# Token tiles one behind the other around each normalisation, and GpSimd for g and b

**Trace summary.** One profiled execution on the slowest core, in us unless ns is written; L12 is line 12 of the kernel. 1 busy time (PEld: TensorE's weight loads), 2 busy tenths in 40 slices (PEclk: granted clock), 3 DMA queues, 4 the chain that ended last, 5 costly groups with the idle time before them and its releaser, 6 DMA issues.

```text
span 2407.8 us, 30138 instructions
## 1 busy us (share of the span) xinstructions
PE 2271.3 (94%) x10384; PEld 1882.3 (78%) x10384; DVE 1727.3 (72%) x1899; ACT 1105.3 (46%) x1374; POOL 203.1 (8%) x388
## 2 busy tenths in 40 slices
PE   3689999989999999999989999998999999999996
PEld 2577887868888888888867888876888888888885
DVE  6889888877777766767868777786666555555566
ACT  2235643356435435435444554435643543543542
POOL 2211111101001001000000000100000000000000
PEclk9789999989999999999989999998999999999998
DMA  9987988958888888887866877885677666666563
GB/s 352 388 291 282 315 319 323 340 181 283 289 280 292 290 279 290 282 278 271 311 212 208 272 249 268 286 285 185 215 240 238 210 212 211 215 203 195 181 218 112
DMA packets 174668, 623.13 MB, mean 259 GB/s; under 512 B 19664, under 2 KB 20432, under 8 KB 174032
## 3 DMA queue, kind: packets, MB, share of 16 engines
q1 hardware_dynamic: 114064, 407.50, 49.2%
q0 software_dynamic: 55296, 201.35, 25.0%
q10 hardware_dynamic: 5184, 12.59, 1.7%
HBM read 619.27 MB, written 2.10 MB: 258 GB/s over the span
## 4 chain that ended last, share of the span: by engine, by line
PE 85%; DVE 9%; issue 3%; ACT 2%; DMA 1%; ACTq 0%; SPq 0%; DVEq 0%; POOLq 0%
PE bank L1119 27%; PE bank L1121 27%; PE bank L1120 26%; DVE mod_acc L696 4%; PE bank L1168 2%; PE bank L1143 1%; DVE w_lo L681 1%; ACT w_hi L413 1%; ACT utmp L430 1%; DVE xt L798 1%; PE bank L1152 0%; DMA Z<-w_mod_dram 0%; DVE xt L801 0%; DMA lnc<-ln_cols_dram 0%; DMA raw<-w_out_dram 0%
## 5 line engine op out<-in xcount | busy, mean ns | idle before, releaser
L681 DVE TENSOR_TENSOR w_lo<-raw,w_hi 128x1024 fp32r<-128x1024 f32 x768 | 937.7, 1224 | 595.2 <-ACT w_hi L413 593.0
L413 ACT ACTIVATE w_hi<-raw 128x1024 fp32r<-128x1024 f32 x768 | 811.9, 1059 | 1140.7 <-PE bank L1121 1015.7
L1119 PE MATMUL bank<-w_hi,u_hi 128*128 128x512 f32 x1792 | 717.5, 400 | 5.7 <-DVE u_lo L739 5.7
L1121 PE MATMUL bank<-w_lo,u_hi 128*128 128x512 f32 x1792 | 702.9, 392 | 0.0
L1120 PE MATMUL bank<-w_hi,u_lo 128*128 128x512 f32 x1792 | 702.2, 392 | 0.0
L1119 PE MATMUL bank<-w_hi,m_hi 128*128 128x512 f32 x1280 | 501.1, 391 | 4.5 <-DVE m_lo L739 3.3
L1121 PE MATMUL bank<-w_lo,m_hi 128*128 128x512 f32 x1280 | 498.9, 390 | 0.0
L1120 PE MATMUL bank<-w_hi,m_lo 128*128 128x512 f32 x1280 | 498.7, 390 | 0.0
L1119 PEld LDWEIGHTS bank<-w_hi,u_hi 128*128 128x128 f32 x1792 | 340.2, 190 | 76.6 <-DVE u_lo L739 7.3
L1121 PEld LDWEIGHTS bank<-w_lo,u_hi 128*128 128x128 f32 x1792 | 339.2, 189 | 72.6
L1120 PEld LDWEIGHTS bank<-w_hi,u_lo 128*128 128x128 f32 x1792 | 340.2, 190 | 69.9 <-issue 1.4
(11 more groups left out here) (107 smaller groups left out, 933.7 us busy)
## 6 DMA issues: line engine op xcount, KB each, us to landing
raw<-w_ff_dram SPq DMA_DIRECT2D x512, 512.0 KB, 3.9
mod_raw<-w_mod_dram POOLq DMA_DIRECT2D x320, 512.0 KB, 5.4
raw<-w_in_dram SPq DMA_DIRECT2D x192, 512.0 KB, 5.1
Z<-w_mod_dram POOLq DMA_DIRECT2D x64, 512.0 KB, 8.9
raw<-w_out_dram SPq DMA_DIRECT2D x64, 512.0 KB, 5.6
gate<-b_rows_dram ACTq DMA_DIRECT2D x4, 1024.0 KB, 4.7
Z<-ln_g_dram ACTq DMA_DIRECT2D x16, 256.0 KB, 7.0
Z<-ln_b_dram ACTq DMA_DIRECT2D x16, 256.0 KB, 9.3
```

The costliest lines, as they stand in the source:

```text
L413: nc.scalar.activation(w_hi[:, j % AHEAD, :], raw[:, j % RAW, :], ACT.Copy).then_inc(hi_ready, 1)
L681: nc.vector.tensor_tensor(w_lo[:, j % AHEAD, :], raw[:, j % RAW, :], w_hi[:, j % AHEAD, :].bitcast(F32), ALU.subtract).then_inc(lo_ready, 1)
L1119: nc.tensor.matmul(o, hi[:, k, tok], wh, start=(k == 0), stop=False)
L1121: ins = nc.tensor.matmul(o, hi[:, k, tok], wl, start=False, stop=(k == KC - 1))
```

**Timings so far.**

| | before |
|---|---|
| median of 3 runs | 2409.71 us |
| profiled execution, its own time | 2409.49 us |
| its span | 2407.8 us |
| PE busy | 2271.3 us (94%) |
| DVE busy | 1727.3 us (72%) |
| ACT busy | 1105.3 us (46%) |
| POOL busy | 203.1 us (8%) |
| chain that ended last | PE 85%, DVE 9%, issue 3%, ACT 2% |
| mean granted TensorE clock | 0.978 |

**Task.**

```python
def _layer_norm(x, g, b):
    mu = jnp.mean(x, axis=-1, keepdims=True)
    var = jnp.mean(jnp.square(x - mu), axis=-1, keepdims=True)
    return (x - mu) * lax.rsqrt(var + LN_EPS) * g + b

for l in range(DEPTH):                                   # 2 layers, x is (1, 256, 2048) f32
    sh1, sc1, g1, sh2, sc2, g2 = split(silu(c) @ w_mod[l] + b_mod[l])
    u = x * (1 + sc1) + sh1
    q, k, v, gate_b, gate_c, h_in = split(u @ w_in[l])   # 2048 -> 6144
    attn = dilated_mixture(rotary(q), rotary(k), v)      # 8 heads of 128
    conv = gate_b * causal_short_conv(gate_c * h_in, conv_w[l])
    mixed = group_rms_norm(concat([attn, conv]), mix_norm_g[l])
    x = _layer_norm(ALPHA * x + (1 + g1) * (mixed @ w_out[l]), ln1_g[l], ln1_b[l])
    u = x * (1 + sc2) + sh2
    ff = square(relu(u @ w_ff1[l])) @ w_ff2[l]           # 2048 -> 8192 -> 2048
    x = _layer_norm(ALPHA * x + (1 + g2) * ff, ln2_g[l], ln2_b[l])
```

**Patch.** In the last unit before a normalisation TensorE runs the last four groups for tile 0 alone and then for tile 1. The residual, the statistics and the normalisation are made for tile 0 and then for tile 1, with slices s = 0 on ScalarE, s = 1 on VectorE, s = 2 and 3 on GpSimd. The transposes are made for one tile and one 512-column slice at a time, in the order `NORM_ORDER`, and the next unit's first four groups also run one tile after the other. Multiplying by g and adding b is GpSimd's, for three of the eight slices in the tail. `acc` is zeroed in the third MLP unit, not after the first. The stores at the end are eight in place of four.

Not shown: the semaphores and waits that go with it, `fill_job` and `fill_low` for one tile and slice, and the loops that call the new functions. `ahead(unit, j)` prepares the weights of the group four further on.

```diff
+NORM_ORDER = [(0, 0), (0, 1), (1, 0), (1, 1), (0, 2), (1, 2), (0, 3), (1, 3)]
+EARLY = GROUPS - AHEAD
+POOL_LAST = [(0, 1), (0, 2), (1, 3)]
...
+            def normalise(fill):
+                for t in range(T):
+                    pool.wait_ge(norm_ready, 2 * (fill - 1) + t + 1)
+                    for s in (2, 3):
+                        sl = xt[:, t, s * NCOL:(s + 1) * NCOL]
+                        nc.gpsimd.tensor_scalar(sl, sl, rst[:, t:t + 1], nmu[:, t:t + 1], ALU.mult,
+                                                ALU.add).then_inc(xhat_pool, 1)
+            def gain(fill, s, tiles=range(T)):
+                pool.wait_ge(gb_in[s], 32 * fill)
+                if fill < 2 * DEPTH:
+                    wait_job(pool, JOB[("fill", fill)] + NORM_ORDER.index((T - 1, s)))
+                for t in tiles:
+                    wait_xhat(pool, fill, t, s)
+                sl = slice(s * NCOL, (s + 1) * NCOL)
+                for a, op in enumerate((ALU.mult, ALU.add)):
+                    for t in tiles:
+                        ins = nc.gpsimd.tensor_tensor(xt[:, t, sl], xt[:, t, sl], lngb[:, s, a, :], op)
+                    if a == 0:
+                        steps[0] += 1
+                        ins.then_inc(pool_step, 1)
+                        pool.wait_ge(pool_step, steps[0])
+                ins.then_inc(x_pool, 1)
+            steps = [0]
+            ends, q = [], 0
+            for count in (MIX_SLABS[0], FF_SLABS[0], MIX_SLABS[1]):
+                q += count * KC
+                ends.append(q // MODS + 1)
+            ends.append((SLABS - START_SLABS) * KC // MODS)
+            start = 1
+            for i, end in enumerate(ends):
+                with pool.Fori(start, end) as r:
+                    for k in range(MODS):
+                        pool.wait_ge(mod_used, MODS * r + (first + k - MODS + 1))
+                        pool.dma_start(mod_raw[:, k:k + 1, :], chunk(r * MODS + (first + k))).then_inc(mod_in[k], 16)
+                if i < 3:
+                    normalise(i + 1)
+                    for s in range(4):
+                        gain(i + 1, s)
+                start = end
+            for t, s in POOL_LAST:
+                gain(2 * DEPTH, s, (t,))
...
-            def fill_unit(fill, unit, side):
-                deviation(norm_index(fill))
-                normalise(fill, 0)
+                nc.scalar.activation(sd[:, cols], ve[:, cols], ACT.Sqrt).then_inc(sd_ready, 1)
+            def last_unit(fill, unit, side):
+                for j in range(EARLY):
+                    ahead(unit, j)
+                    side(j)
+                for j in range(EARLY, GROUPS):
+                    side(j)
+                ahead(unit, EARLY)
+                deviation(norm_index(fill, 0), slice(0, 1))
+                ahead(unit, EARLY + 1)
+                normalise(fill, 0, 0)
+                ahead(unit, EARLY + 2)
+                fill_job(fill, 0)
+                deviation(norm_index(fill, 1), slice(1, 2))
+                fill_job(fill, 1)
+                normalise(fill, 1, 0)
+                ahead(unit, EARLY + 3)
                 load_gate_bias(fill)
-                normalise(fill, 1)
-                fill_job(fill, 0)
-                fill_job(fill, 1)
-                normalise(fill, 2)
                 fill_job(fill, 2)
                 fill_job(fill, 3)
+            def first_unit(fill, unit, side):
                 for j in range(GROUPS):
                     ahead(unit, j)
-                    if j == 0:
-                        normalise(fill, 3)
-                    if j in (1, 4):
-                        fill_job(fill, 4 if j == 1 else 6)
-                        fill_job(fill, 5 if j == 1 else 7)
+                    if j < 4:
+                        fill_job(fill, 4 + j)
                     side(j)
...
@@ -662,9 +770,10 @@
                 mixer(layer)
                 mlp(layer)
             fill = 2 * DEPTH
-            deviation(norm_index(fill))
-            for s in range(4):
-                normalise(fill, s)
+            for t in range(T):
+                deviation(norm_index(fill, t), slice(t, t + 1))
+                for s in range(4):
+                    normalise(fill, t, s)
...
+            def last_tile(fill, unit, alpha, t):
+                par = unit % 2
+                if t == 0:
+                    dve.wait_ge(half_done, fill)
+                else:
+                    dve.wait_ge(pair_used, 8 * unit + 8)
+                sl = slice(3 * NCOL, 4 * NCOL)
+                pr = pacc[par][t]
+                sync(nc.vector.tensor_tensor(pr[:], pr[:], gate[:, sl], ALU.mult))
+                ins = nc.vector.scalar_tensor_tensor(out=xt[:, t, sl], in0=xt[:, t, sl], scalar=alpha, in1=pr[:],
+                                                     op0=ALU.mult, op1=ALU.add)
+                if t == T - 1:
+                    ins.then_inc(acc_read[par], 1)
+                    dve.wait_ge(acc_read[par], unit // 2 + 1)
+                else:
+                    sync(ins)
+                sync(nc.vector.bn_stats(stats[:, t, 3, :], xt[:, t, sl]))
+                sync(nc.vector.bn_aggr(mv[:, t, :], stats[:, t, :, :]))
+                nc.vector.tensor_scalar(ve[:, t:t + 1], mv[:, t, 1:2], LN_EPS, None, ALU.add).then_inc(var_ready, 1)
+            def last_unit(fill, unit, alpha, side):
+                for j in range(EARLY):
+                    ahead(unit, j)
+                    side(j)
+                for j in range(EARLY, GROUPS):
+                    side(j)
+                modulation(fill)
+                last_tile(fill, unit, alpha, 0)
+                last_root(fill, 0)
+                normalise(fill, 0, 1)
+                ahead(unit, EARLY)
+                last_tile(fill, unit, alpha, 1)
+                fill_low(fill, 0)
+                last_root(fill, 1)
+                ahead(unit, EARLY + 1)
+                fill_low(fill, 1)
+                ahead(unit, EARLY + 2)
+                normalise(fill, 1, 1)
+                ahead(unit, EARLY + 3)
+                fill_low(fill, 2)
+                fill_low(fill, 3)
+            def first_unit(fill, unit, side):
                 for j in range(GROUPS):
                     ahead(unit, j)
-                    if j in (1, 4):
-                        fill_low(fill, 4 if j == 1 else 6)
-                        fill_low(fill, 5 if j == 1 else 7)
-                    if j in (2, 3, 5, 6):
-                        gain(fill, (2, 3, 5, 6).index(j))
+                    if j < 4:
+                        fill_low(fill, 4 + j)
                     side(j)
...
@@ -1061,6 +1214,7 @@
                 sl = slice(s * NCOL, (s + 1) * NCOL)
                 par = s % 2
                 if s == 0:
+                    dve.wait_ge(x_pool, 4 * (2 * layer + 1))
                     u = U_LAYER * layer + U_MIX + 8 * (BLOCKS - 1)
...
@@ -1091,11 +1245,15 @@
             for layer in range(DEPTH):
                 mixer(layer)
                 mlp(layer)
-            statistics(2 * DEPTH)
-            dve.wait_ge(norm_ready, 2 * DEPTH)
-            for s in range(4):
-                normalise(s)
-                gain(2 * DEPTH, s)
+            fill, unit = 2 * DEPTH, DEPTH * U_LAYER - 1
+            last_tile(fill, unit, 1.0, 0)
+            last_root(fill, 0)
+            gain(0, 0)
+            last_tile(fill, unit, 1.0, 1)
+            last_root(fill, 1)
+            gain(3, 0)
+            for s in range(3):
+                gain(s, 1)
...
+            def half(label, slot, k0, o, t, hi, lo):
+                pe.wait_ge(lo_ready, label + 1)
+                for kk in range(GK):
+                    k = k0 + kk
+                    wh = w_hi[:, slot, kk * NCOL:(kk + 1) * NCOL]
+                    wl = w_lo[:, slot, kk * NCOL:(kk + 1) * NCOL]
+                    tok = slice(t * P, (t + 1) * P)
+                    nc.tensor.matmul(o[:], hi[:, k, tok], wh, start=(k == 0), stop=False)
+                    nc.tensor.matmul(o[:], lo[:, k, tok], wh, start=False, stop=False)
+                    ins = nc.tensor.matmul(o[:], hi[:, k, tok], wl, start=False, stop=(k == KC - 1))
+                return ins
+            def last_unit(unit, hi, lo, side):
+                par = unit % 2
+                pe.wait_ge(acc_read[par], unit // 2)
+                for j in range(EARLY):
+                    group(8 * unit + j, j % AHEAD, GK * j, pacc[par], hi, lo)
+                    side(j)
+                for j in range(EARLY, GROUPS):
+                    ins = half(8 * unit + j, j % AHEAD, GK * j, pacc[par][0], 0, hi, lo)
+                    if j == GROUPS - 1:
+                        ins.then_inc(half_done, 1)
+                    side(j)
+                for j in range(EARLY, GROUPS):
+                    half(8 * unit + j, j % AHEAD, GK * j, pacc[par][1], 1, hi, lo).then_inc(pair_used, 1)
+            def first_unit(fill, unit, side):
+                par = unit % 2
+                done = fill_split(fill, 0)
```

(120 more changed lines are left out.)

108 lines of the change are left out of this document (61 added, 47 removed).

**Forecast.** TensorE was taken to bound the kernel nearly everywhere, VectorE and ScalarE around normalisations. 24 us from three normalisations plus 9 us in the tail made 33 us: 2409.7 - 33 = 2376.7, predicted 2377 us, range 2366 to 2388.

**Effect.** The edit hardly moved the run time (-0.47%).

| | before | after |
|---|---|---|
| median | 2410.15 us (5 runs, 2409.13 to 2411.99) | 2399.05 us (6 runs, 2397.28 to 2402.03) |
| ratio to before, 95% interval | | 0.9953 (0.9940 to 0.9967) |
| profiled execution, its own time | 2409.49 us | 2399.88 us |
| its span | 2407.8 us | 2398.2 us |
| DVE busy | 1727.3 us | 1736.8 us |

The account below looks back on a forecast made before the run.

Parts of the forecast that it names:

- The hole before the first matmul of the next unit: TensorE's stop at each inner normalisation: 12.7 us, to become some 3.6; 9 us less hole, 2 us from the clock.
- 8 us net per inner normalisation: 9 us less hole plus 2 us from the clock, less 3 us for ScalarE's narrower jobs; three times, 24 us.
- GpSimd's passes in place of VectorE's, at no cost: Sixteen g and b passes per normalisation, unpriced; at twice VectorE's 0.65 us each they end before anything waits.
- 9 us in the tail: After the last matmul: tile 0 early, three slices on GpSimd; last gain ends about 10 us behind instead of 19.
- The way to the other side: Rival: GpSimd's passes cost several times VectorE's or slow it, 15 us a normalisation, 2420 us; chance of slower 0.05.

**Why the prediction was wrong.**

The forecast was 2377 us, in a range of 2366 to 2388, from a sum of 33 us; the direction was right, and the measured 2399.05 us (0.9953 of before) lies outside, at a third of the gain. The main cause is one step. GpSimd's sixteen passes per normalisation, which multiply x by g and add b, stood in the sum at nothing, on the word that even at twice VectorE's time they would end before anything waits. They took nearly three times VectorE's time, 30 us for the sixteen, and nothing waited for what they write. But while they run they slow VectorE: its weight low halves took up to 2.31 us instead of 1.23 and its operand low halves 1.75 instead of 0.69, and TensorE waited 9.9 us for those. Cut to 8 columns they let the kernel run in 2384.28 us, 14.8 us less (17 by the ratios to the kernel before).

- **The hole before the first matmul of the next unit, 12.7 to some 3.6 us.** Right: it measured 3.6 us, with the transposes in it, and the granted clock from 510 to 515 us was 0.91 instead of 0.50.
- **8 us net per inner normalisation, 24 in all.** Too much even for the new order by itself: with the passes of g and b back on VectorE, where they were before, the three stages won 5.0, 4.8 and 9.0 us, 18.8 in all. Only with the passes nearly taken away (8 columns) did they win 3.4, 8.5 and 9.5 us, 21.4 in all. As changed, with the passes on GpSimd, the first stage lost 1.4 us and the others won 3.7 and 6.1, 8.4 in all. In the first stage of the changed kernel TensorE also waited 1.30 us for a sum over a slab of the modulation, which the shorter pass of tile 0 asks for earlier, and the granted clock was then 0.50 for 6.8 us. With that sum two groups later the profiled stage took 6.5 us less, but the median only 2.5 us, with overlapping intervals, so the share of this in the median is open.
- **GpSimd's passes in place of VectorE's, at no cost.** This is the step that failed. Against the kernel with 8-column passes the whole ones cost 7.0 us on VectorE (2391.31 us with them back there) and 14.8 us on GpSimd, so the move made the changed kernel slower. The old kernel with these passes moved to GpSimd measured 1.0009 (1.0000 to 1.0019) of its time, no gain. GpSimd passes with one tensor source in place of two lasted as long, 30 us, and left VectorE nearly alone: 2387.69 us. So what costs is the form of the passes, with two tensor sources, beside VectorE's own rows with two, and not GpSimd's being busy. By the Trainium skill, "SBUF — State Buffer", section "Who interferes with whom", a VectorE instruction with two SBUF inputs contends with a GpSimd one that reads SBUF. The trace agrees: 1.23 us became 2.31, and beside GpSimd's passes of the same form in the tail a row of VectorE that reads PSUM and SBUF kept its 0.69 us.
- **9 us in the tail.** Mis-sized: it won 1.6 us, 33.0 to 31.4 from the last weight copy to the end. The last gain (the last pass of g and b) ended 13.4 us behind the last matmul, where 10 were forecast and 19 measured before; GpSimd's passes had stretched VectorE's small rows of the root (0.69 and 1.11 us instead of 0.16) and its last gains (1.63 and 1.74 us instead of 0.69). And a term was missing: GpSimd's closing drain ended 8.3 us behind its last pass, at 2397.97, and so the program ended 4.4 us behind the last store's landing at 2393.83, where it was 0.4 us before. With the last slice given to VectorE the tail took 26.0 us, 7.0 less than before, near the 9.
- **The way to the other side,** GpSimd's passes slowing VectorE for 15 us a normalisation, to 2420 us. The mechanism was named and was the one that acted; it cost about 5 us a normalisation, a third of that price, and it belonged into the sum and not only into the rival.

**What to carry to other kernels.**

Before work goes to GpSimd to relieve VectorE, look at what VectorE does at that moment. If its rows read two SBUF tensors and the new passes do too, count on each of those rows growing by nearly a pass: here by 1.06 to 1.08 us beside passes of 1.26 us at their shortest. Then ask whether something waits for these rows. Breaking up a chain into two tiles is worth a run by itself: here it won 18.8 us over three normalisations with the passes left on VectorE, and 8.4 us with them on GpSimd. And give GpSimd its last work early enough: here its drain ended 8.3 us behind its last pass, and the program ended only behind the drain.

**What the runs showed of the hardware.**

- What stretches depends on the form. VectorE's two-source rows beside GpSimd's two-source passes: both stretch (1.23 to 2.31 us, and 1.26 to 2.28 us at most). Beside GpSimd's one-source passes VectorE's weight rows stay at 1.2 us or take up to 1.70, and GpSimd's passes stretch from 0.76 to up to 4.5 us.
- Even one-column rows of VectorE with two sources took 0.69 and 1.11 us instead of 0.16 while GpSimd had a pass.
- GpSimd's drain at the end of the program ended 8.3 us behind its last pass, in the changed kernel (2389.71 to 2397.97 us) and with the last tail slice on VectorE (2377.74 to 2386.00 us).
- TensorE waited for the slab sum ahead of the first normalisation in five kernels with the new order. Behind waits of 1.30, 1.95 and 2.09 us the granted clock was 0.50 for 6.8 us, behind one of 2.24 us for 3.4 us, and behind one of 1.50 us it did not fall.
